# A hybrid decoder layer in fp32 on eight cores: finer parts of the first two weight tiles, a convolution split in two, one scaling moved up

### What does this kernel compute?

```python
proj = u @ w_in                                   # q, k, v, g_gla, z_lr, x_rg, g_rg
q, k, v, g_gla, z_lr, x_rg, g_rg = jnp.split(proj, IN_SPLITS, axis=-1)
...
log_a = jax.nn.log_sigmoid((z_lr @ gla_w_gate + gla_b_gate).astype(jnp.float32)) / GATE_TAU
o, s_new = gla_chunked(q, k, v, log_a, s_gla)     # gated linear attention, chunks of 64
o = o * lax.rsqrt(jnp.mean(jnp.square(o), axis=-1, keepdims=True) + RMS_EPS) * gla_norm_g.astype(jnp.float32)
y_gla = o.reshape(B, T, GLA_WIDTH).astype(u.dtype) * jax.nn.silu(g_gla)
xc, buf_new = causal_conv(x_rg, conv_buf, rg_conv_w, rg_conv_b)   # width 4, depthwise
hs, h_new = rg_lru(xc, h_rg, rg_w_a, rg_b_a, rg_w_x, rg_b_x, rg_lambda)
y_rg = hs * jax.nn.gelu(g_rg)
y = jnp.concatenate([y_gla, y_rg], axis=-1) @ w_out
...
x = layer_norm(DN_ALPHA * x + mix, ln1_g[l], ln1_b[l])
x = layer_norm(DN_ALPHA * x + swiglu(x, ffn_w_gate[l], ffn_w_up[l], ffn_w_down[l]), ln2_g[l], ln2_b[l])
```

### Which lines change?

Three edits. The first two weight tiles come in five parts instead of three: chunks 0, 1, 2 singly, then 3 to 4, then 5 to 7; the same order of parts and x is taken by the DMA queue, ScalarE and VectorE. `rg_conv(3)` is made in two pieces, columns 0 to 687 behind tile 7's low part and columns 688 to 1035 behind tile 9's, and ScalarE takes tile 11's high part ahead of the convolution's half copies. In both layer norms the first `scale_pair` stands ahead of the third `shift_pair`.

```diff
-        HEADS = [slice(0, 2), slice(2, 5), slice(5, KC)]
+        HEADS = [slice(0, 1), slice(1, 2), slice(2, 3), slice(3, 5), slice(5, KC)]
+        HEAD_LAST = len(HEADS) - 1
...
-            head(0, 0)
-            x_part(0)
-            x_part(1)
-            head(1, 0)
-            for i in range(2, 6):
+            for c in range(4):
+                head(0, c)
+                x_part(NCH * c)
+                x_part(NCH * c + 1)
+                head(1, c)
+                x_part(NCH * c + 2)
+            for i in range(12, 15):
                 x_part(i)
-            head(0, 1)
-            head(1, 1)
-            for i in range(6, 15):
-                x_part(i)
-            head(0, 2)
-            head(1, 2)
+            head(0, 4)
+            head(1, 4)
...
                 for c, u in START_ORDER:
                     t, k = UNITS[u]
-                    if k == 0 and c in HEAD_FIRST[:2]:
+                    if k == 0 and c in HEAD_FIRST[:HEAD_LAST]:
                         pe.wait_ge(head_low[t], HEAD_FIRST.index(c) + 1)
...
             tile_highs(10)
+            tile_highs(11)
             half_copies(3)
-            tile_highs(11)
             kdt_highs(6)
...
-            def rg_conv(c):
+            def rg_conv(c, chunks=NCH, c0=0):
 
                 if c >= 2:
                     dve.wait_ge(xc_used, c - 1)
-                dve.wait_ge(proj_read, UNITS.index((XR_TILES[c], NCH - 1)) + 1)
-                x = xc[c % 2]
-                step(dve.tensor_scalar(x[:, :], xr[:, c, 0:XW], cw[:, 0, c:c + 1], par[:, PA_CB + c:PA_CB + c + 1],
+                dve.wait_ge(proj_read, UNITS.index((XR_TILES[c], chunks - 1)) + 1)
+                c1 = XW if chunks == NCH else chunks * CN
+                x = xc[c % 2][:, c0:c1]
+                step(dve.tensor_scalar(x, xr[:, c, c0:c1], cw[:, 0, c:c + 1], par[:, PA_CB + c:PA_CB + c + 1],
                                        ALU.mult, ALU.add))
...
             tile_lows(7)
+            rg_conv(3, 2)
             kdt_lows(2)
             kdt_lows(3)
             tile_lows(8)
-            rg_conv(3)
             kdt_lows(4)
             kdt_lows(5)
             tile_lows(9)
+            rg_conv(3, NCH, 2 * CN)
             tile_lows(10)
...
                 shift_pair(2)
+                scale_pair(0)
                 shift_pair(4)
-                scale_pair(0)
                 scale_pair(2)
```

More of the change, by code:

```diff
@@ L274, in build @@
         wgate_loaded, xo_loaded, state_loaded = sem("wgate_loaded"), sem("xo_loaded"), sem("state_loaded")
-        head_loaded = [[sem(f"head_loaded{n}_{i}") for i in range(2)] for n in range(2)]
+        head_loaded = [[sem(f"head_loaded{n}_{i}") for i in range(4)] for n in range(2)]
         head_high, head_low = ([sem(f"{name}{n}") for n in range(2)] for name in ("head_high", "head_low"))
@@ L379, in head @@
                 sp.dma_start(raw[n][:, HEADS[i], :], wt[n][:, HEADS[i], :]).then_inc(
-                    head_loaded[n][i] if i < 2 else tile_loaded[n], 16)
-            head(0, 0)
-            x_part(0)
-            x_part(1)
-            head(1, 0)
-            for i in range(2, 6):
-                x_part(i)
-            head(0, 1)
-            head(1, 1)
-            for i in range(6, 15):
-                x_part(i)
-            head(0, 2)
-            head(1, 2)
+                    head_loaded[n][i] if i < HEAD_LAST else tile_loaded[n], 16)
+            for c in range(4):
[5 more added lines that the diff above has]
+            for i in range(12, 15):
+                x_part(i)
+            head(0, 4)
+            head(1, 4)
             sp.dma_start(par[:, :], par_in).then_inc(par_loaded, 16)
@@ L539, in start_units @@
                     t, k = UNITS[u]
-                    if k == 0 and c in HEAD_FIRST[:2]:
+                    if k == 0 and c in HEAD_FIRST[:HEAD_LAST]:
                         pe.wait_ge(head_low[t], HEAD_FIRST.index(c) + 1)
-                    elif k == 0 and c == HEAD_FIRST[2]:
+                    elif k == 0 and c == HEAD_FIRST[HEAD_LAST]:
                         pe.wait_ge(tile_low, t + 1)
@@ L896, in head_highs @@
             def head_highs(n, i):
-                act.wait_ge(head_loaded[n][i] if i < 2 else tile_loaded[n], 16)
+                act.wait_ge(head_loaded[n][i] if i < HEAD_LAST else tile_loaded[n], 16)
                 act.activation(hi[n][:, HEADS[i], :], raw[n][:, HEADS[i], :], ACT.Copy).then_inc(
-                    head_high[n] if i < 2 else tile_high, 1)
+                    head_high[n] if i < HEAD_LAST else tile_high, 1)
             act.preload_act_table_set(TANH_EXP)
-            head_highs(0, 0)
-            x_highs(0)
-            x_highs(1)
-            head_highs(1, 0)
-            for i in range(2, 6):
-                x_highs(i)
-            head_highs(0, 1)
-            head_highs(1, 1)
-            for i in range(6, 15):
-                x_highs(i)
-            head_highs(0, 2)
-            head_highs(1, 2)
+            for c in range(4):
+                head_highs(0, c)
+                x_highs(NCH * c)
+                x_highs(NCH * c + 1)
+                head_highs(1, c)
+                x_highs(NCH * c + 2)
+            for i in range(12, 15):
+                x_highs(i)
+            head_highs(0, 4)
+            head_highs(1, 4)
             act.wait_ge(par_loaded, 16)
@@ L1132, in head_lows @@
             def head_lows(n, i):
-                if i < 2:
+                if i < HEAD_LAST:
                     dve.wait_ge(head_high[n], i + 1)
@@ L1137, in head_lows @@
                 dve.tensor_tensor(lo[n][:, HEADS[i], :], raw[n][:, HEADS[i], :], hi[n][:, HEADS[i], :].bitcast(F32),
-                                  ALU.subtract).then_inc(head_low[n] if i < 2 else tile_low, 1)
-            head_lows(0, 0)
-            x_lows(0)
-            x_lows(1)
-            head_lows(1, 0)
-            for i in range(2, 6):
-                x_lows(i)
-            head_lows(0, 1)
-            head_lows(1, 1)
-            for i in range(6, 15):
-                x_lows(i)
-            head_lows(0, 2)
-            head_lows(1, 2)
+                                  ALU.subtract).then_inc(head_low[n] if i < HEAD_LAST else tile_low, 1)
+            for c in range(4):
+                head_lows(0, c)
+                x_lows(NCH * c)
+                x_lows(NCH * c + 1)
+                head_lows(1, c)
+                x_lows(NCH * c + 2)
+            for i in range(12, 15):
+                x_lows(i)
+            head_lows(0, 4)
+            head_lows(1, 4)
             for i in range(15, 18):
@@ L1188, in _ @@
             tile_lows(2)
[L1190 removed]
+            def rg_conv(c, chunks=NCH, c0=0):
                 if c >= 2:
                     dve.wait_ge(xc_used, c - 1)
[L1194 to L1196 removed]
+                dve.wait_ge(proj_read, UNITS.index((XR_TILES[c], chunks - 1)) + 1)
+                c1 = XW if chunks == NCH else chunks * CN
+                x = xc[c % 2][:, c0:c1]
+                step(dve.tensor_scalar(x, xr[:, c, c0:c1], cw[:, 0, c:c + 1], par[:, PA_CB + c:PA_CB + c + 1],
                                        ALU.mult, ALU.add))
                 for j in range(1, 4):
[L1199 removed]
+                    ins = dve.scalar_tensor_tensor(out=x, in0=xr[:, c, j + c0:j + c1], scalar=cw[:, j, c:c + 1], in1=x,
                                                    op0=ALU.mult, op1=ALU.add)
@@ L1202, in rg_conv @@
                         step(ins)
-                ins.then_inc(conv_ready, 1)
+                if chunks == NCH:
+                    ins.then_inc(conv_ready, 1)
             def rg_decay(c):
```

1 line of the change is left out of this document (removed).

### Where does the old version spend its time?

The page is one execution under the profiler, slowest core; times in us unless marked ns, Lnnn a source line. Parts: engine busy times, 40 slices in busy tenths (PEclk is TensorE's granted clock), DMA queues, the critical chain, the costliest instruction groups (busy, mean ns, idle before and its releaser), DMA issues.

```text
span 304.3 us, 5591 instructions; the slowest of 8 cores (301.2 to 304.3 us)
## 1 busy us (share of the span) xinstructions
PE 292.2 (96%) x2390; PEld 279.3 (92%) x2390; DVE 140.9 (46%) x274; ACT 119.6 (39%) x223; POOL 12.4 (4%) x36
## 2 busy tenths in 40 slices
PE   8899999999999799999999999999999999999990
PEld 7699987989899779999999999999999999999990
DVE  1578937699967993977523740000010000002115
ACT  3575557899696529341461350000000002000104
POOL 1020010010000000000001300000000000000200
PEclk9999999999999799999999999999999999999997
DMA  6999997050279969773467768888899888850002
GB/s 138 271 252 325 321 294 165 0 137 4 75 271 258 342 229 291 270 274 139 153 263 279 258 210 293 284 277 286 286 285 291 289 283 275 280 177 2 0 2 74
DMA packets 15753, 65.46 MB, mean 215 GB/s; under 512 B 2032, under 2 KB 7024, under 8 KB 10096
## 3 DMA queue, kind: packets, MB, share of 16 engines
q1 hardware_dynamic: 15408, 64.04, 65.6%
q0 software_dynamic: 320, 1.06, 1.5%
HBM read 63.19 MB, written 0.84 MB: 210 GB/s over the span
## 4 chain that ended last, share of the span: by engine, by line
PE 84%; DVE 5%; ACT 5%; DMA 3%; SPq 1%; issue 1%; ACTq 0%; DVEq 0%
PE ps L814 26%; PE ps L857 13%; PE ps L690 9%; PE ps L531 7%; PE ps L532 6%; PE ps L533 6%; PE ps L806 3%; DMA x_all<-xt 3%; PE ps L600 3%; PE ps L629 2%; PE ps L630 1%; PE ps L631 1%; PE ps L820 1%; DVE xc L1199 1%; PE ps L764 1%; PE ps L679 1%
## 5 line engine op out<-in xcount | busy, mean ns | idle before, releaser
L814 PE MATMUL ps<-x,slot 128*128 128x136 f32 x672 | 78.0, 279 | 0.0
L814 PEld LDWEIGHTS ps<-x,slot 128*128 128x128 f32 x672 | 77.9, 190 | 0.0
L531 PE MATMUL ps<-xr_all,hi 128*128 128x344 f32 x144 | 47.3, 329 | 1.6 <-DVE xr_all L1129 1.3
L532 PE MATMUL ps<-xr_all,hi 128*128 128x344 f32 x144 | 46.0, 319 | 0.0
L533 PE MATMUL ps<-xr_all,lo 128*128 128x344 f32 x144 | 45.9, 319 | 0.0
L857 PE MATMUL ps<-hid,slot 128*128 128x136 f32 x352 | 41.3, 279 | 0.0
L857 PEld LDWEIGHTS ps<-hid,slot 128*128 128x128 f32 x352 | 41.0, 190 | 0.0
L1461 DVE TENSOR_TENSOR hid<-sl,ps 128x136 f32<-128x136 f32 x21 | 6.2, 297 | 68.8 <-PE ps L814 68.2
L1118 ACT ACTIVATE sl<-ps 128x136 f32<-128x136 f32 x21 | 6.0, 284 | 67.6 <-PE ps L814 67.6
L531 PEld LDWEIGHTS ps<-xr_all,hi 128*128 128x128 f32 x144 | 27.0, 188 | 5.8 <-issue 4.0
L690 PE MATMUL ps<-x_own,slot 128*128 128x136 f32 x224 | 27.2, 280 | 0.0
(11 more groups left out here) (232 smaller groups left out, 366.2 us busy)
## 6 DMA issues: line engine op xcount, KB each, us to landing
slot<-stream SPq DMA_DIRECT2D x44, 1024.0 KB, 5.5
x_all<-xt SPq DMA_DIRECT2D x24, 172.0 KB, 7.4
raw<-xn SPq DMA_DIRECT2D x7, 512.0 KB, 4.2
raw<-wt SPq DMA_DIRECT2D x4, 512.0 KB, 11.8
xs<-xc POOLq DMA_DIRECT2D x4, 259.0 KB, 5.7
t<-xz_in SPq DMA_DIRECT2D x2, 516.0 KB, 10.5
soft<-xz_in SPq DMA_DIRECT2D x2, 516.0 KB, 12.2
cum<-xz_in SPq DMA_DIRECT2D x2, 516.0 KB, 14.9
```

The costliest lines, as they stand in the source:

```text
L531: pe.matmul(out, hi[b][:, c, :], xh[k][:, c, :], start=(c == 0), stop=False)
L532: pe.matmul(out, hi[b][:, c, :], xl[k][:, c, :], start=False, stop=False)
L814: return pe.matmul(ps[2 * m + f % 2][:, 0:W], weight(B_GU + (2 * f + m) * KC + c), x1[:, c, :], start=(c == 0), stop=(c == KC - 1))
```

### How fast was the old version?

| | us |
|---|---|
| median of 3 runs | 306.15 (304.45 to 306.94) |
| the profiled execution, its device time | 306.05 |
| its span, slowest core (core 3) | 304.3 |
| spans of the eight cores | 301.2 to 304.3 |
| mean granted clock of the cores | 0.986 to 0.993 |

### What happened to the run time?

Change in run time: -1.0%.

The changed kernel takes 303.53 us in the median of 11 runs, the kernel before on the same chip 306.28. The ratio of after to before is 0.990, 95% interval 0.987 to 0.992: about 3 us faster, with the 1% (3.1 us) that a measurement of this kernel can tell inside the interval. The forecast was 302.0 with 300.3 to 304.6. The time lies in the range; the gain, 3.1 us by the ratio, is 0.9 us smaller than forecast. (Many runs, of every kernel, had two or four cores at a mean clock near 0.90 or lower, for a cause that no run here shows; those runs are left out of all ratios, and those cores out of all averages.)

A forecast was written before the change was run, and what follows sets the result against it. The prediction took PE, busy 96% of the slowest core's span, as the bound. Convolution waits 1.6, clock 1.7, first stage 0.4 and layer norms 0.3 sum to 4.0 us, from 306.05 to 302.0, range 300.3 to 304.6.

The forecast's parts named there:

- Split of the convolution: State products: PE's waits of 0.47 and 1.12 us for a key part and a low part go, together 1.6 us.
- The clock: State products, core 3: with the waits gone the clock stays high, saving 1.7 us; bounds 0 and 1.7.
- Rival 1: Clock's loss isn't saved: it falls at the same place or elsewhere on a slow core; 303.7 us, chance 0.27.
- The first stage: Start: finer parts shorten PE's waits for x parts; 0.4 us kept at the slowest core, between 0 and 0.7.
- the mild form of rival 3: Start: some 0.2 us per additional transfer, no clock fall; takes away the 0.4 us, 302.4; within the forecast's 0.55.
- rival 3: Start: queue pays by transfer, not byte; four more cost 3.2 us, clock falls too; slower, 308.5 us, chance 0.06.
- the room at tile 3: Behind tile 3's DMA: z could end at 49.6, PE used it at 50.32; 0.7 us limits the start's gain.
- Layer norms: Last layer norm: first scaling ahead of the third shift saves 0.3 us, at most 0.4; first layer norm 0.
- Rivals 2: Start gives its full waits, as the slowest core's DMAs come earlier too: 1.6 us more, 300.4 us, chance 0.08.
- Rival 4: First stage's edit does nothing and the convolution's wait moves to another low part; about 304.5 us, chance 0.04.
- Sum: Whole kernel: all terms together save 4.0 us, from the profiled execution's 306.05 to 302.0 us.

The follow-up runs named there:

- e8_spread: Changed kernel with the sample's second row of small products cut in two around one own-column tile; ratio to the kernel before 0.986.
- e11_spread_only: Kernel before with only the sample's second row of small products cut in two around one own-column tile; ratio 0.998.
- e2_heads: Kernel before with only the first two weight tiles in five parts instead of three; one undisturbed run, 307.09 us.
- e7_heads_t3: Kernel before with the five-part start and tile 3 issued ahead of the last two xz transfers, convolution in one piece; ratio 1.001.
- e1_conv: Kernel before with only the convolution split and tile 11's high part ahead of the half copies; undisturbed runs 303.51 and 303.25 us.

### Why was the prediction right and where it was wrong?

**Split of the convolution: right, the size a little low.** 1.6 us of waits were counted, 2.0 came (65.1 to 63.07 on cores without a fall). The 0.4 us more is what a wait costs beyond its idle time: set core 0 of before against core 0 of after, and behind the wait of 0.48 us the cores are 0.63 further apart, behind that of 1.11 us 1.38 further. I counted the idle times. The pieces took 3.55 and 2.30 us against 3.5 and 2.3. The key parts are ready at 93.9 for a turn at 97.7, tile 9 at 95.1, some 3 us early, as worked out; the gate products came 3.6 us nearer to the low-rank gate (3.3 predicted, one fall included). The second piece's extra VectorE work reached nothing.

**The clock: the term's size was right at its place, the sum over the kernel was not.** The state products' fall cost 1.56 us (1.7 predicted) and is gone on every core of every kernel with the split. But the term was taken as if the slowest core then had no fall. In six of the nine undisturbed runs of the changed kernel the slowest core has the mean clock of one fall; in the profiled execution all falls stand behind the small products, and I take them to stand there in the others too. Rival 1 named this, the fall in another place on a slow core, and gave 303.7; measured were 303.53. The profiled execution, 303.47, comes just as near to it by luck: its slowest core had no fall, and the late tile 3 made up the difference. Rival 1 drew its case from core 0's mean clock and did not go on to look where that core fell, 145 to 149 us, which the trace of before held. The gain is there nonetheless: of 28 undisturbed runs of before 17 had a slowest core with the mean clock of two falls, of the nine after none (the slowest core of 307.6 and that of 309.9 us had a lower clock still).

In a fall the clock is granted at 0.50 (1.2 GHz), and core 1's rows show PE without any pause before its fall: 4.00 of 4.00 us busy at 1.00. What stood ahead were 20 small products. The Trainium skill, page "TensorE: Matmul & The Clock Gate", section "Part 1: The HAM clock gate", says that the clock follows how busy the tensor engine was. The rows of the state products and of the first stage agree, with their waits ahead of the falls. Those of core 1 show no idle time ahead of the fall, so the profile's busy time doesn't tell this fall beforehand; what removed it in e8_spread and e11_spread_only was nothing but the order of the products.

**The first stage: this step failed.** 0.4 us was counted as saved, with 0 to 0.7 as bounds. The wait at 12 to 16 us went as described, but nothing was kept, since four more transfers cost 0.3 us each. That was the mild form of rival 3 (0.2 us per transfer, 302.4); I dismissed it with "the bytes are the same". The row it was weighed against, nine parts issued in 7.07 us, is the time of a full queue and can't tell bytes from transfers; the row just ahead of it in the same trace could have (0.45 us for each of two transfers of 192 KB, the same as for an x part). The Trainium skill, page "DMA: Bandwidth & Descriptors", section "Rules for kernel authors", which says to coalesce and that under 64 KB one pays mostly for overhead, was nearer. The trace leans its way at just 64 KB: 250 GB/s from 12 to 16 us with five parts against 289 with three. And the room at tile 3, 0.7 us on core 3 (0.6 by the row, as z ended at 49.31 + 0.39 = 49.70), was read on one core of one execution. The DMA that bounds it lands at other times on other cores; where it is late the slowest core is made: 4.47 us of waiting on core 7, 1.9 us late for PE. That is the step by which the profiled execution missed (+ 1.37 where - 0.4 stood).

**Layer norms: right.** 0.35 us in place (0.92 to 0.57), 0.3 counted; the first layer norm gave nothing (PE's start there is 175.89 in the earlier trace rows, not 176.1, which changes nothing). But the number is less firm than it looks. In kernels with the old order ScalarE's first output came 0.93, 0.95, 0.83, 0.83 and 0.65 us behind rstd (before, e11_spread_only, e2_heads, e7_heads_t3, e1_conv), equal on all eight cores of each; with the new order 0.57 to 0.59 in each of eight. So the edit is worth 0.07 to 0.37 us, by what else is in the program.

**Rivals 2, 3 and 4.** The start gave no full waits, and no kernel was slower than before through the queue. The price per transfer, 0.3 us, is above the 0.2 us from which rival 3 decides with its two falls, and below the 1.05 us without them: the state products' fall did not come back, and a fall in the first stage came on 3 of 96 cores. Rival 4's first half was true, the second was not: no convolution wait came back.

**Sum.** Predicted - 4.0, measured - 3.1 by the ratio. In the profiled executions, + 1.37 at the start for - 0.4, - 2.0 for - 1.6, - 1.56 for - 1.7, - 0.35 for - 0.3.

### What carries over to other kernels?

Cut the span at two or three marks that every core passes and compare core by core: here the piece between two marks repeats to 0.04 us, so a single execution tells a wait of 0.4 us, a clock fall and a late DMA apart, which eleven whole times don't. Hold a kernel only against the old one that ran beside it: between series the old one differs by 0.8 us here. Before counting a saved clock fall, find every place in the trace where any core falls; the slowest of eight cores keeps a fall as long as one such place is left. A finer order of arrival moves a wait; it only saves it if the extra transfers cost nothing.

### What did the hardware show that I had not expected?

- TensorE's clock fell to 0.50 while the profile shows PE never idle, behind a row of 20 products of 8 to 128 columns, on 26 of 64 cores; with one own-column tile in the middle of the row, on none of 32.
- A wait of PE costs more than its idle time: 0.63 us for 0.48 and 1.38 us for 1.11.
- Four more DMAs in the same bytes delayed the last x part's issue by 1.2 us; while the queue had room, SyncE took 0.43 us to issue 64 KB and 0.45 us for 192 KB.
- One and the same instruction chain of VectorE and ScalarE took 0.35 us more or less in different programs and the same on all cores of one program. The cause stays open: not the number of VectorE's instructions alone, since e1_conv and e7_heads_t3 have equally many, and only the former has the longer form.
